# Eight experts as one run of equal steps: an expert's last down product moves behind the next expert's first gate and up, and SiLU waits for gate alone

## The diff under test

All engines take their steps from one generator, `expert_steps`. For an expert that is not the first, step 0 has a predecessor too, step 6 of the expert before, and so it has 6 units like the others: the former rest (transpose, 2 down units) stands in it behind the gate. Only the last expert keeps a rest. The hooks move one step later (`back` from steps 0 to 3 to steps 1 to 4, `fetch` from steps 2 to 5 to steps 3 to 6). In ACT's queue SiLU moves ahead of the split of the second down unit, and waits for the use of the second *gate* unit; the wait for the last up unit goes to DVE's product `mu`. SP's loop becomes 3 passes, with expert 0 and expert 7 written out. The count and the size of all products, splits and transfers stay the same.

```diff
-        def gu(f):
-            return 6 * f - 2 if f else 0
+        def expert_steps(i, u, first, last):
+            i1 = i - 1 if isinstance(i, int) else i + (-1)
+            for f in range(FB + last):
+                head = first and f == 0
+                n = u if head else u + 6 * f - 2
+                prev = None if head else (f - 1, i) if f else (FB - 1, i1)
+                yield f, n, n + (4 if f < FB else 0), prev
...
                 def hook(f):
-                    if prev and f in (0, 1, 2, 3):
-                        back(i - 1 if isinstance(i, int) else i + (-1), 1 - j, f)
-                    if next_ and f in (2, 3, 4, 5):
-                        fetch(i + 1, i + 1, 1 - j, f)
-                body(i, j, u, r, hook)
+                    if prev and f in (1, 2, 3, 4):
+                        back(i - 1 if isinstance(i, int) else i + (-1), 1 - j, f - 1, 4)
+                    if next_ and f in (3, 4, 5, 6):
+                        fetch(i + 1, i + 1, 1 - j, f - 1)
+                body(i, j, u, r, hook, not prev, not next_)
...
-                    with sp.Fori(0, NEXP // 2) as i:
-                        for j in range(2):
-                            expert(i * 2 + j, u_moe + j * U_EXP, i * (2 * U_EXP // LOOP))
+                    expert(0, None, u_moe, 0, first=True)
+                    with sp.Fori(0, NEXP // 2 - 1) as i:
+                        for j in (1, 2):
+                            expert(i * 2 + j, i * 2 + (j - 1), u_moe + j * U_EXP, i * (2 * U_EXP // LOOP))
+                    expert(NEXP - 1, NEXP - 2, u_moe + (NEXP - 1) * U_EXP, 0, last=True)
...
-                            if f:
-                                act.wait_ge(moe_p.sem, moe_p.at("ht%d" % (f - 1), 0, i))
-                                omo.inc(AC(fT[:, (f - 1) % 2, 0].rearrange("p a b -> p (a b)"), ps[:, 2 + (f - 1) % 2, :], ACT.Copy),
-                                        "he%d" % (f - 1))
-                                high(act, n, r)
-                                high(act, n + 1, r)
+                            if prev:
+                                fp, ip = prev
+                                act.wait_ge(moe_p.sem, moe_p.at("ht%d" % fp, 0, ip))
+                                omo.inc(AC(fT[:, fp % 2, 0].rearrange("p a b -> p (a b)"), ps[:, 2 + fp % 2, :], ACT.Copy),
+                                        "he%d" % fp)
+                                high(act, nd, r)
                             if f < FB:
-                                wait_used(act, u + gu(f) + 3, r)
+                                wait_used(act, n + 1, r)
                                 act.wait_ge(moe_v.sem, moe_v.at("mu%d" % (f - 1), 0, i) if f else moe_v.at("mu%d" % (FB - 1), 0, i - 1))
                                 omo.inc(AC(f_hs[0], ps[:, 0, :], ACT.Silu), "si%d" % f)
                                 hook(f)
+                            if prev:
+                                high(act, nd + 1, r)
...
                             if f < FB:
                                 dve.wait_ge(moe_a.sem, moe_a.at("si%d" % f, 0, i))
+                                wait_used(dve, n + 3, r)
                                 omo.inc(TT(f_hid[f % 2], f_hs[0], ps[:, 1, :], ALU.mult), "mu%d" % f)
-                                if f:
+                                if f > 1:
                                     hook(f)
```

More of the change, by code:

```diff
@@ L464, in experts @@
             for f in (0, 1, 2, 3):
-                back(NEXP - 1, 1, f)
+                back(NEXP - 1, 1, f, 0)
             def second(e, x):
@@ L559, in _, with expert @@
                 else:
-                    def expert(e, u, i=0):
+                    def expert(e, e1, u, i=0, first=False, last=False):
                         we = [A[n][0, bass.ds(e, 1)].rearrange("e (k p) n -> (e k) p n", p=P)
                               for n in ("w_e_gate", "w_e_up")]
-                        wd = A["w_e_down"][0, bass.ds(e, 1)].rearrange("e (f k p) n -> (e f) p k n", p=P, k=2)
-                        for f in range(FB + 1):
+                        wd, wd1 = (None if x is None else A["w_e_down"][0, bass.ds(x, 1)].rearrange("e (f k p) n -> (e f) p k n", p=P, k=2)
+                                   for x in (e, e1))
+                        for f, n, nd, prev in expert_steps(0, u, first, last):
                             if f < FB:
@@ L917, in fetch, with body @@
                                     "ge%d" % h)
-                    def body(i, slot, u, r, hook):
-                        for f in range(FB + 1):
-                            n = u + gu(f)
+                    def body(i, slot, u, r, hook, first, last):
+                        for f, n, nd, prev in expert_steps(i, u, first, last):
                             if f < FB:
@@ L937, in body @@
                                 hook(f)
-                    experts(act, fetch, body, lambda i, slot, f: None)
+                            if prev:
+                                high(act, nd + 1, r)
+                    experts(act, fetch, body, lambda i, slot, f, more: None)
                 if l == 0:
@@ L1337, in fetch, with back @@
                             opr.inc(ins, "ga%d" % h)
-                    def back(i, slot, f):
+                    def back(i, slot, f, more):
                         g = f - 1
@@ L1367, in body @@
                                     n += 1
-                            if f:
-                                pe.wait_ge(moe_v.sem, moe_v.at("hl%d" % (f - 1), 0, i))
+                            if prev:
+                                pe.wait_ge(moe_v.sem, moe_v.at("hl%d" % fp, 0, ip))
+                                if fp == 0:
+                                    pe.wait_ge(post_v.sem, post_v.at("ye", 0, i - 1))
                                 for h in range(2):
[L1371 to L1376, removed]
+                                    prod(nd + h, r, [(ps[:, 4 + n_, :], fT[:, b, 0, 2 * h + k], fT[:, b, 1, 2 * h + k],
+                                                      k * 1024 + n_ * 512, fp + h + k == 0, fp == FB - 1 and h + k == 2)
+                                                     for k in range(2) for n_ in range(2)])
                     experts(pe, fetch, body, back)
@@ L1881, in fetch, with back @@
                                        hTe[slot][0][:, 4 * h:4 * h + 4].bitcast(F32), ALU.subtract), "gl%d" % h)
-                    def back(i, slot, f):
+                    def back(i, slot, f, more):
                         if f == 0:
-                            dve.wait_ge(unit_used, i * U_EXP + (sp_(u_moe) + U_EXP + WRING))
+                            dve.wait_ge(unit_used, i * U_EXP + (sp_(u_moe) + U_EXP + WRING + more))
                             dve.wait_ge(post_p.sem, post_p.at("sc1", 0, i + (-1)))
```

44 lines of the change are left out of this document (21 added, 23 removed).

## What the kernel has to compute

```python
def swiglu(h, wg, wu, wd):
    return (jax.nn.silu(h @ wg) * (h @ wu)) @ wd

def moe_swiglu(h, w_router, wg, wu, wd):
    logits = (h @ w_router).astype(F32)
    top_v, top_i = lax.top_k(logits, TOP_K)
    wts = jax.nn.softmax(top_v, axis=-1)
    combine = jnp.sum(jax.nn.one_hot(top_i, N_EXPERTS, dtype=F32) * wts[..., None], axis=-2).astype(h.dtype)
    out = jnp.zeros_like(h)
    for e in range(N_EXPERTS):
        out = out + combine[..., e:e + 1] * swiglu(h, wg[e], wu[e], wd[e])
    return out
```

## Where the time went without the edit

| | us |
|---|---|
| median of 3 runs | 2515.44 (2514.61 to 2516.43) |
| the profiled execution, its own time | 2519.49 |
| its span, first to last instruction | 2517.7 |
| the experts' stage in it, first to last product | about 1404 to 2476 |

### Its profile

The page is one execution under the profiler, slowest core; times in us unless marked ns, Lnnn a source line. Parts: engine busy times, 40 slices in busy tenths (PEclk is TensorE's granted clock), DMA queues, the critical chain, the costliest instruction groups (busy, mean ns, idle before and its releaser), DMA issues.

```text
span 2517.7 us, 33172 instructions
## 1 busy us (share of the span) xinstructions
PE 2298.4 (91%) x12052; PEld 1897.3 (75%) x12052; DVE 1688.4 (67%) x1929; ACT 1197.5 (48%) x1213; POOL 130.5 (5%) x171
## 2 busy tenths in 40 slices
PE   6999999798997899999887799999899999999994
PEld 4988677577996898766676687878787777878782
DVE  6677465545545677555554787878687878788783
ACT  4443211423334444222252475667566666667671
POOL 1020100100001011010100000000000000000000
PEclk8999999898998899999997899999999999999997
DMA  7445322253555545323141598989899898989891
GB/s 253 155 156 178 103 87 79 84 167 118 169 182 165 162 154 181 115 91 122 59 151 50 214 359 305 350 315 343 288 353 328 328 328 310 338 321 360 310 346 71
DMA packets 276954, 537.98 MB, mean 214 GB/s; under 512 B 9421, under 2 KB 89357, under 8 KB 276805
## 3 DMA queue, kind: packets, MB, share of 16 engines
q1 hardware_dynamic: 273124, 526.23, 59.7%
q0 software_dynamic: 3680, 9.80, 1.3%
HBM read 532.32 MB, written 3.67 MB: 213 GB/s over the span
## 4 chain that ended last, share of the span: by engine, by line
PE 75%; issue 12%; DVE 5%; ACT 4%; DMA 3%; POOL 0%; DVEq 0%; ACTq 0%; SPq 0%; POOLq 0%
PE ps L971 34%; PE ps L974 17%; PE ps L1030 6%; PE ps L1141 4%; PE ps L1129 3%; ACT wsp L426 2%; PE ps L953 2%; DVE wsp L431 1%; PE ps L1335 1%; DMA ring<-in_w_ada 1%; PE ps L1155 1%; PE ps L1346 1%; PE ps L1015 1%; DVE dnx L1636 1%; DMA ring<-in_w_e_down 1%
## 5 line engine op out<-in xcount | busy, mean ns | idle before, releaser
L431 DVE TENSOR_TENSOR wsp<-ring,wsp 128x2048 fp32r<-128x2048 f32 x469 | 1062.6, 2288 | 245.8 <-ACT wsp L426 240.9
L426 ACT ACTIVATE wsp<-ring 128x2048 fp32r<-128x2048 f32 x469 | 891.4, 1915 | 363.5 <-PE ps L974 225.0
L971 PE MATMUL ps<-wsp,hT 128*128 128x512 f32 (+1 forms) x3456 | 797.4, 380 | 64.1 <-ACT wsp L426 48.4
L971 PEld LDWEIGHTS ps<-wsp,hT 128*128 128x128 f32 x3456 | 614.0, 193 | 187.8 <-issue 46.8
L974 PE MATMUL ps<-wsp,hT 128*128 128x512 f32 (+1 forms) x1728 | 410.5, 371 | 1.7 <-DVE wsp L431 1.4
L974 PEld LDWEIGHTS ps<-wsp,hT 128*128 128x128 f32 x1728 | 303.4, 190 | 62.2 <-DVE wsp L431 7.8
L971 PE MATMUL ps<-wsp,fT 128*128 128x512 f32 x1072 | 273.7, 401 | 22.2 <-ACT wsp L426 20.6
L971 PEld LDWEIGHTS ps<-wsp,fT 128*128 128x128 f32 x1072 | 206.2, 194 | 67.2 <-issue 22.3
L974 PE MATMUL ps<-wsp,fT 128*128 128x512 f32 x536 | 143.2, 393 | 0.4 <-DVE wsp L431 0.4
L1030 PE MATMUL ps<-hT,wsp 128*128 128x256 f32 x1152 | 142.2, 287 | 0.0
L1030 PEld LDWEIGHTS ps<-hT,wsp 128*128 128x128 f32 x1152 | 141.3, 195 | 0.0
(11 more groups left out here) (269 smaller groups left out, 1898.1 us busy)
## 6 DMA issues: line engine op xcount, KB each, us to landing
ring<-in_w_e_gate SPq DMA_DIRECT2D x112, 1024.0 KB, 7.2
ring<-in_w_e_up SPq DMA_DIRECT2D x112, 1024.0 KB, 7.0
ring<-in_w_e_down SPq DMA_DIRECT2D x112, 1024.0 KB, 6.6
ring<-in_w_in SPq DMA_DIRECT2D x60, 1024.0 KB, 5.4
ring<-in_w_ada SPq DMA_DIRECT2D x48, 1024.0 KB, 5.3
ring<-in_w_ff_gate SPq DMA_DIRECT2D x11, 1024.0 KB, 5.3
ring<-in_w_ff_up SPq DMA_DIRECT2D x11, 1024.0 KB, 5.4
ring<-in_w_ff_down SPq DMA_DIRECT2D x11, 1024.0 KB, 5.5
```

The lines of the kernel that those rows point to most:

```text
L426: act.activation(part(u, 0), unit(u), ACT.Copy).then_inc(unit_hi, 1)
L431: dve.tensor_tensor(part(u, 1), unit(u), part(u, 0).bitcast(F32), ALU.subtract).then_inc(unit_lo, 1)
L971: mm(o, (hi, lo)[x], part(u, 0)[:, c:c + wide], start=(first and x == 0), stop=False)
```

## On the chip

The kernel now needs 2.4% less time.

| | us |
|---|---|
| median before, in the same comparison (4 runs) | 2515.03 (2512.82 to 2516.43) |
| median after (4 runs) | 2453.3 (2450.86 to 2457.54) |
| ratio, with its 95% interval | 0.9757 (0.974 to 0.9774) |
| the profiled execution of after, its own time | 2457.54 |
| its span | 2455.5 |

The change takes 62 us off. The forecast was 2465 us with 2450 to 2487 around it, so the time lies in the range, 12 us under the number, and where rival A had it (2453 us, 20%); it lies outside the 2457 to 2480 us that the forecast itself gave (58%). I read the same views as before, in the same order.

A forecast was written before the change was run, and what follows sets the result against it. PE, busy 91% of the span, was taken as the bound. Removing stalls saves 62 us, less 12 given back: 50 us off the profiled 2519.5 us, so the median goes from 2515.4 to 2465 us, range 2450 to 2487.

The forecast's parts named there:

- rival A: Experts' stage: stalls go, PE stays the bound, units never late at 2.93 us each; 62 us less, 2453 us; 20%.
- The bound now, and the stalls: Experts' stage: PE bounds; two stalls at each of 7 borders, 2.6 us plus 1.6 slow clock each, go: 29 + 29 us.
- SiLU between the down splits: ACT's queue: SiLU ahead of the second down split priced at nothing; 0.6 us a step if ACT had no time.
- DVE's product behind the first step: DVE's queue: the product, now holding the wait for the last up unit, takes 0.7 us; priced at nothing.
- `ye`: Hook one step later, 1.22 us on DVE: hidden behind ACT's 1.9 us split; otherwise 7 x 1.2 = 8 us.
- `gl1`: End of the next expert's gather, now in step 6: done by 10.5 us, PE needs it at 13.1; 2.6 us spare.
- Rival C: Expert borders: stalls change place, `gl1` or the product over 2.6 us late; half the gain, 2488 us; 7%.
- What is given back: Experts' stage: loss from PE and transfers being nearly level, 7 + 3, plus 2 for loops: 12 us.
- the two split cadences: Two stretches of the earlier trace where transfers set the pace: 2.93 and 3.02 us a split, 123.1 or 127.0 us per 42 units.
- Slow clock: PE at half clock behind stalls, 1.6 us each; 1.7 us more behind each of two loop turns, which stays.
- Rival B: Experts' stage: transfers bind at 3.11 us a unit; 1048 us, 24 us less, 2491 us; 12%.
- Rival D: Slower than before: PE waits for units and its clock drops; 28 waits eat the gain, 40 give 2541 us; 3%.

The follow-up runs named there:

- Two experiments: Kernel before with only SiLU's and DVE's part of the change: 2496.3 us; on top, ACT splits the rest's first down unit ahead of its copy: 2482.7 us.
- loops written out and the end reordered: Changed kernel with experts' loops of PE, ACT, DVE and SP unrolled, ACT splitting the last rest's first down unit before its copy: 2448.3 us, again 2445.8 us.
- the run with eight matmuls: Changed kernel with 8 instead of 12 matmuls per expert unit, leaving out those with the activations' remainder; transfers and splits whole: 2428.3 us, 0.965.

## Looking back

### Why the prediction came out so, point by point

**The bound now, and the stalls.** Right. Both stalls of each of the 7 borders are gone with their slow clock, and expert 0's step 0 waits 0.85 us where 0.9 stood in the sum. Two experiments shorten them one after the other (2.58 to 0.86 us, then 2.58 to 1.41) and show the waits that the prediction worked out. One sentence was too wide: not behind each stall did PE run at half clock, but behind 13 of 16. For the 14 border stalls the starts of units in the trace of before give this: the unit behind a stall begins 2.8 us late and takes 1.44 us more in the mean, 59.3 us in all, where the sum has 14 x 4.2 = 58.8. The 62 us removed stand.

**Costed at nothing.** SiLU between the down splits, DVE's product behind the first step, `ye`, `gl1`: no wait of PE for any of them within the stage (the 1.4 us for `hT` L1887 stand ahead of its first product). Rival C did not come.

**What is given back** is the step that was wrong, and why the time fell to rival A: 12 us in the sum, at most 4 measured. The step reads "Two limits that lie so near each other do not meet without loss"; for that I took 1 us for each of seven experts, 3 for the last and 2 for SP's turns. PE needs 124.8 us for a middle expert (loops written out). The changed kernel's six took 756 us, 7 over six times that; 2.6 are the issue waits of the turns, which stand in the sum apart, and some 4 are left. With a quarter fewer bytes it is 3 us over, with loops written out and the end reordered 2.5 in both profiles. So 4 us at most were given back. The last expert, for which I gave 3 us more, took 124.6, 2.6 of them its wait at the end. Of the two split cadences of the earlier trace rows, 2.93 was the transfers' own with four places in the ring, as the run with eight matmuls shows over 800 us, and not only behind a pause; 3.02, which I took to be as likely, was not. With it the forecast would have been rival A.

**Slow clock.** The sum let stand the slow matmuls behind two loop turns (2 x 1.7) and behind the last wait (about 1.5), and took 2.11 us of issue for each turn. (The second turn of before took 2.29.) In this profile the turns took 1.57 and 1.01 us, and the clock stayed at 1.00 throughout the stage; in two further profiles of the changed kernel it fell behind the last wait. The stage is 18 us shorter than the sum had it (68 against 50): 8 from what is given back, 3.4 + 1.5 + 1.6 from here, 14.5 together. Of the other 3 to 4 at most 1 lies in the border stalls (59.3 against 58.8 us, above). The stage shows 1.2 us of short waits for splits and remainders, so less than 4 may have been given back; the rest stays open, and each side is one execution.

**Rival B and its page.** The Trainium skill, SBUF — State Buffer, section "The DMA setup-cost knee (why "@ 1 MiB" ≠ asymptote)", gives 330 to 340 GB/s for a transfer of 1 MiB. The trace does not agree for this kernel: the stage's slices show 340 to 368, and the run with eight matmuls 358 over 800 us. Only with a place less in the lead does the stage fall to 321. That is with 1.6 transfers at a time in place of 2.4; no run here shows the page's own case, one transfer by itself.

**Rival D.** No sign: the only waits left are too few, and the clock never fell in the profile of after.

### What to carry to other kernels

When a loop's first and last turns are short ones, PE stands at them although every full turn is hidden: fill the short turn with the neighbour's work before you reorder the other engines' queues, which here gave 34 of 62 us at most. When a stall goes and the next limit is 1% away, work out that limit from a long stretch in full flow (or measure it by making the bound engine's work smaller) and don't subtract much for the nearness: here it cost 4 us of 1004 at most. A place in the ring is also a transfer in flight; one fewer of four cost 100 us.

### What was not expected of the hardware

**The clock after one and the same wait.** Before, most waits of 2.6 us were followed by matmuls at half clock, 13 of 16; three were not. One of them, where the next unit begins 3.36 us later and not 4 to 5:

```profile
1821.62 2.10 PE L971 MATMUL ps<-wsp,hT 128*128 128x512 f32 x8 [2.58 <-ACT wsp L426]
...
1824.98 1.99 PE L971 MATMUL ps<-wsp,hT 128*128 128x512 f32 x8
```

In the run with SiLU alone moved, only two of the eight waits of 2.58 us were. In the changed kernel's first profile the last wait of 2.58 us was not; in another profile of the same kernel it was. Window around this wait in the first:

```profile
2403.00:2413.00 10.00, 6.86 (x30) 4.85 (x28) 5.54 (x4) 4.21 (x3) 0.00 (x0) 1.00 0.01 2
```

and in the second:

```profile
2399.00:2410.00 11.00, 7.68 (x28) 5.68 (x26) 5.89 (x4) 4.20 (x3) 0.00 (x0) 0.84 0.01 2
```

Waits of 0.8 to 1.9 us had none in the runs with all of PE's work. What decides between the two stays open.

**What a wait costs beyond itself at full clock.** Behind the 1.41 us wait shown above the next unit begins 3.24 us later (1526.57 to 1529.81), where 2.72 is regular. Most of these 0.5 us are a second wait, for DVE's remainder of the same unit, which DVE starts only after its work on the transposed block (1.20 us for four matmuls in place of 1.07). Where PE idled for "issue" and the remainder was ready, only 0.11 us are left (1778.13 to 1780.96); eight matmuls take 2.1 us behind a transpose without any wait as well.

**The loop's turn varies.** On PE it took 0.45 to 1.57 us in three profiles of the changed kernel, and nothing when written out. The Trainium skill, Runtime: NRT & Kernel Launch, section "Instruction fetch mechanics", has it that a taken branch can force a fetch of instructions before the engine goes on; that the gap goes with the branch agrees. But the DMA view counts no packet of its instruction queue in the 1.6 and 1.0 us in which PE idled (1776.5 to 1778.2 and 2029.1 to 2030.3), though one stands within 3 us ahead of each; so no run here shows a fetch as the cause, nor does the page give its time.
